# Reading the turned input before its norm factor is known, and scaling the products instead

## The edit

TensorE turns x itself, in four parts as each is added (or lands), into PSUM banks 2, 3, 6 and 7; hT_hi and hT_lo are made from that with the gains alone. ScalarE makes the first four chunks of hT_hi, VectorE the other four. The factor per token is worked out afterwards, behind the first two low parts of the second layer, and it scales what is read from the products: the token blocks on their way out of PSUM, cv the same, the gates inside the tanh, the logits of C by a factor per query, and ckT by a row of factors that one more product makes (a matrix of ones with a diagonal). The two evictions to ckT move from ScalarE to VectorE. The DMA issues at the start are in another order: x in two halves, of the small constants only the gains ahead of the weights. The first block's w_hi moves from GpSimd to ScalarE, and GpSimd issues its two loads first. In the second layer the first block is loaded in two pieces, and ScalarE may cast it one set of down products earlier.

```diff
+        def turned_x_of(k):
+
+            bank = (2 if k < 4 else 6) + k % 4 // 2
+            return ps[:, bank, (k % 2) * T:(k % 2 + 1) * T]
+
...
-            sp.dma_start(x[:], a["x"].rearrange("b (t p) d -> p (b t) d", p=P)).then_inc(x_in, 16)
-            sp.dma_start(cst[:, C_ID:C_ID + P], a["consts"][:, C_ID:C_ID + P]).then_inc(consts_in, 16)
-            sp.dma_start(small[:], a["small"].rearrange("l p n -> p l n")).then_inc(consts_in, 16)
+            sp.dma_start(cst[:, C_ID:C_ID + P], a["consts"][:, C_ID:C_ID + P]).then_inc(ident_in, 16)
+            for half in range(2):
+                c = slice(half * 512, half * 512 + 512)
+                sp.dma_start(x[:, :, c], a["x"].rearrange("b (t p) d -> p (b t) d", p=P)[:, :, c]).then_inc(x_in[half], 16)
+            sp.dma_start(small[:, 0, 0:KC], a["small"][0, :, 0:KC]).then_inc(gains_in, 16)
             stream = a["stream"]
             c = KC * width(0) // 2
             sp.dma_start(ring[:, 0, 0:c], stream[0, :, 0:c]).then_inc(first_in, 16)
             sp.dma_start(ring[:, 0, c:2 * c], stream[0, :, c:2 * c]).then_inc(slot_in[0], 16)
             sp.dma_start(cst[:, P:NCONST], a["consts"][:, P:NCONST]).then_inc(tables_in, 16)
+            sp.dma_start(small[:, 0, KC:NSMALL], a["small"][0, :, KC:NSMALL]).then_inc(small_in, 16)
+            sp.dma_start(small[:, 1, :], a["small"][1]).then_inc(small_in, 16)
...
+                    if i == 0:
+                        sp.dma_start(ring[:, s, 0:c], stream[l * PER_LAYER, :, 0:c]).then_inc(first_in, 16)
+                        sp.dma_start(ring[:, s, c:n], stream[l * PER_LAYER, :, c:n]).then_inc(slot_in[s], 16)
+                        continue
...
+                pool.dma_start(wup[:], a["up"][l]).then_inc(up_in, 16)
+                pool.dma_start(cbias[:].rearrange("p h t -> p (h t)"), a["rel"][l]).then_inc(cb_in, 16)
                 if not l:
                     rstd(l, 0)
-                    pool.wait_ge(first_in, at(first_in, 0, 1))
-                    pool.tensor_copy(part_of(w_hi, 0), raw_half(0)).then_inc(hi_made, 1)
-                pool.dma_start(wup[:], a["up"][l]).then_inc(up_in, 16)
-                pool.dma_start(cbias[:].rearrange("p h t -> p (h t)"), a["rel"][l]).then_inc(cb_in, 16)
+                low_part(l, 0)
+                low_part(l, 1)
                 if l:
                     rstd(l, 0)
-                    pool.wait_ge(xn_dve, at(xn_dve, l))
-                    low_part(l, 0)
-                else:
-                    low_part(0, 0)
-                for n in range(1, 2 * B_GL):
+                for n in range(2, 2 * B_GL):
                     low_part(l, n)
...
             def turn_norm(l):
 
-                pe.wait_ge(xn_act, at(xn_act, l))
-                pe.wait_ge(xn_dve, at(xn_dve, l))
-                for k in range(KC):
-                    for tt in range(TT):
-                        o = (k % 2) * T + tt * P
-                        ins = pe.transpose(ps[:, k // 2, o:o + P], xn[:, tt, k * P:(k + 1) * P], ident)
-                        if tt and k % 2:
-                            ins.then_inc(xnT_ps, 1)
+                for n, part in enumerate(ADDED):
+                    tt, half = part // 2, part % 2
+                    if l:
+                        pe.wait_ge(x_added, at(x_added, l - 1, 4 * NG + n + 1))
+                    else:
+                        pe.wait_ge(x_in[half], at(x_in[half], 0, 1))
+                    for k in range(4 * half, 4 * half + 4):
+                        ins = pe.transpose(turned_x_of(k)[:, tt * P:(tt + 1) * P], x[:, tt, k * P:(k + 1) * P], ident)
+                    ins.then_inc(xnT_ps, 1)
...
-                            if n < 2 and tt == 0 and i == 0:
+                            if n == 0 and tt == 0 and i == 0:
                                 pe.wait_ge(hT_act, at(hT_act, l, k + 1))
+                            if n == 1 and tt == 0 and i == 0:
+                                pe.wait_ge(hT_high, at(hT_high, l, k - 3))
                             if n < 2 and tt == 0 and h is hT_lo:
...
                 zdone = [1, 3, 8, 11]
+                pe.wait_ge(norm_row, at(norm_row, l, 2))
+                pe.wait_ge(z_act, at(z_act, l, zdone[2]))
+                pe.wait_ge(z_dve, at(z_dve, l, zdone[2]))
+                if not l:
+                    pe.wait_ge(tables_in, at(tables_in, 0, 1))
+                mm(ps[:, 0, 0:T], cst[:, C_ONE:C_ONE + P], diagonal).then_inc(row_ps, 1)
...
+                pe.wait_ge(row_sb, at(row_sb, l))
...
-                act.wait_ge(slot_in[s], at(slot_in[s], l, n // 2 // WAYS + 1))
+                if n:
+                    act.wait_ge(slot_in[s], at(slot_in[s], l, n // 2 // WAYS + 1))
+                else:
+                    act.wait_ge(first_in, at(first_in, l))
                 if n >= 2:
                     act.wait_ge(half_ps, at(half_ps, l, n - 1))
                 elif l:
-                    act.wait_ge(down_ps, at(down_ps, l - 1))
+                    act.wait_ge(down_ps, at(down_ps, l - 1, NG - 1))
                 copy(part_of(w_hi, n), raw_half(n)).then_inc(hi_made, 1)
...
             def turned_norm(l):
 
+                act.wait_ge(xnT_ps, at(xnT_ps, l, 2))
                 if not l:
-                    act.wait_ge(consts_in, at(consts_in, 0, 2))
-                for k in range(KC):
-                    act.wait_ge(xnT_ps, at(xnT_ps, l, k // 2 + 1))
-                    gain = small[:, l, S_GA + k:S_GA + k + 1]
-                    copy(hT_hi[:, k, :], ps[:, k // 2, (k % 2) * T:(k % 2 + 1) * T], gain).then_inc(hT_act, 1)
+                    act.wait_ge(gains_in, at(gains_in, 0, 1))
+                for k in range(4):
+                    copy(hT_hi[:, k, :], turned_x_of(k), small[:, l, S_GA + k:S_GA + k + 1]).then_inc(hT_act, 1)
+
+            def norm_squares(l):
+
+                for n, part in enumerate(ADDED):
+                    act.wait_ge(x_added, at(x_added, l, 4 * NG + n + 1))
+                    if n:
+                        act.wait_ge(norm_sums, squares_before(l + 1) + n)
+                    square(part, zf, norm_sums)
+
+            def norm_rows(l):
+
+                act.wait_ge(rstd_ready, at(rstd_ready, l, 1))
+                for tt in range(TT):
+                    copy(diagonal[:, tt * P:(tt + 1) * P], ident, st[:, 8 + tt:9 + tt]).then_inc(norm_row, 1)
+                copy(half_rstd, st[:, 8:10], 0.5).then_inc(norm_row, 1)
+                copy(query_rstd, st[:, 8:10], HD ** -0.5).then_inc(norm_row, 1)
...
             for l in range(L):
-                if not l:
+                if l:
+                    high_part(l, 0)
+                else:
                     for n in range(2):
                         square(n, junk[n], norm_sums)
-                act.wait_ge(rstd_ready, at(rstd_ready, l, 1))
-                copy(xn[:, 0, :], x[:, 0, :], st[:, 8:9]).then_inc(xn_act, 1)
-                if l:
-                    high_part(l, 0)
                 turned_norm(l)
                 if not l:
-                    act.wait_ge(hi_made, at(hi_made, 0, 1))
+                    high_part(l, 0)
                 high_part(l, 1)
+                if l:
+                    norm_squares(l - 1)
+                norm_rows(l)
 
                 def next_high(n):
                     high_part(l, n)
-                copy_tokens(act, l, 0, z_act, copy, next_high)
+                copy_tokens(act, l, 0, z_act, lambda out, in_: copy(out, in_, st[:, 8:9]), next_high)
+                if not l:
+                    act.wait_ge(small_in, at(small_in, 0, 2))
                 for n in range(4):
                     high_part(l, 2 * B_CQ + n + 2)
-                    act.wait_ge(half_ps, at(half_ps, l, 2 * B_CQ + n + 1))
-                    dst = (cqT if n < 2 else ckT)[:, 2 * (n % 2):2 * (n % 2) + 2, :]
-                    copy(dst, ps[:, 4 + n, :].rearrange("p (m t) -> p m t", m=2)).then_inc(c_sb, 1)
+                    if n < 2:
+                        act.wait_ge(half_ps, at(half_ps, l, 2 * B_CQ + n + 1))
+                        copy(cqT[:, 2 * n:2 * n + 2, :], ps[:, 4 + n, :].rearrange("p (m t) -> p m t", m=2)).then_inc(c_sb, 1)
                 high_part(l, 2 * B_CV + 2)
                 act.wait_ge(half_ps, at(half_ps, l, 2 * B_CV + 2))
                 for tt in range(TT):
-                    copy(cv[:, tt, :], ps[:, tt, :]).then_inc(c_sb, 1)
+                    copy(cv[:, tt, :], ps[:, tt, :], st[:, 8 + tt:9 + tt]).then_inc(c_sb, 1)
                 act.wait_ge(turn_ps, at(turn_ps, l, 3))
...
                                 act.wait_ge(logit_sb, at(logit_sb, l, 6))
+                            if n == 1:
+                                act.wait_ge(norm_row, at(norm_row, l))
                             act.activation(gate_tile(n // 2, tt), ps[:, GATE_BANKS[(n - 1 + tt) % 3], :],
-                                           ACT.Tanh, scale=0.5).then_inc(gate_sb, 1)
```

(168 more changed lines are left out.)

## The computation

```python
def rmsnorm(x, g):
    y = x * lax.rsqrt(jnp.mean(x * x, axis=-1, keepdims=True) + EPS)
    return y * g

for l in range(2):
    h = rmsnorm(x, attn_norm_g[l])
    z = h @ w_in[l]                       # 1024 -> 6408 columns
    (aq, ak, av, aiq, aik, aiw, bcq, bckv, bkr, cq, ck, cv, gl) = split_cols(z, IN_SIZES)
    # A: aq, ak, aiq, aik rotated; an indexer picks 64 keys per token; attention over them
    # B: rmsnorm(bcq) @ w_uq, rmsnorm(bckv) @ w_ukv, rotated parts; attention
    # C: attention of cq, ck, cv by chunks with a relative bias
    g = sigmoid(gl)
    mix = g[0] * (o_a @ w_proj_a[l]) + g[1] * (o_b @ w_proj_b[l]) + g[2] * (o_c @ w_proj_c[l])
    x = x + mix @ w_out[l]
    x = x + hier_moe(rmsnorm(x, ffn_norm_g[l]), ...)   # 32 experts, 2 per token
return rmsnorm(x, final_norm_g)
```

## Baseline

| | |
|---|---|
| median of 3 runs | 933.58 us (932.54 to 934.0) |
| the profiled execution | 934.24 us |
| its span | 932.4 us |
| PE busy | 837.3 us (90%) |
| DVE, ACT, POOL busy | 338.2, 285.8, 343.9 us |
| chain that ended last | PE 65%, DMA 24%, DVE 4%, POOL 2%, ACT 2% |

### One profiled run, no edit

How to read it: one execution, slowest core, us unless ns; L and a number is a source line. 1 busy time by engine, 2 the same in 40 slices (tenths; PEclk the granted TensorE clock), 3 DMA queues, 4 the chain that set the end, 5 groups by cost and what they waited for, 6 DMA issues and landing times.

```text
span 932.4 us, 11670 instructions
## 1 busy us (share of the span) xinstructions
PE 837.3 (90%) x4878; PEld 567.1 (61%) x4878; DVE 338.2 (36%) x631; ACT 285.8 (31%) x452; POOL 343.9 (37%) x104
## 2 busy tenths in 40 slices
PE   5999999999989878668889999999999998768885
PEld 4899788788854333323279987887888543233321
DVE  2168636515242222112220984553333322121113
ACT  4344555644310000000253456455443000000002
POOL 5888446678500000000078873466872000000000
PEclk9999999999999999889989999999999999999989
DMA  9864223459989999999985532244698899999995
GB/s 354 343 235 181 91 91 101 170 200 394 349 330 428 429 427 427 427 422 418 407 337 198 211 134 91 91 181 146 266 406 352 337 431 426 429 427 427 415 413 193
DMA packets 33945, 282.86 MB, mean 303 GB/s; under 512 B 2384, under 2 KB 2768, under 8 KB 20192
## 3 DMA queue, kind: packets, MB, share of 16 engines
q1 hardware_dynamic: 33136, 277.82, 74.1%
q0 software_dynamic: 752, 4.23, 1.3%
HBM read 280.99 MB, written 1.05 MB: 303 GB/s over the span
## 4 chain that ended last, share of the span: by engine, by line
PE 65%; DMA 24%; DVE 4%; POOL 2%; ACT 2%; SPq 1%; issue 1%; DVEq 0%; POOLq 0%; ACTq 0%
PE ps L694 61%; DMA ring<-in_stream 19%; DMA extra<-in_stream 5%; POOL w_lo L639 1%; DVE gates L1682 1%; PE ps L1097 1%; DVE xn L1734 1%; SPq L612 1%; DVE xn L1655 0%; SPq L602 0%; ACT ps L1351 0%; ACT w_hi L1261 0%; PE ps L742 0%; PE ps L758 0%; PE ps L841 0%
## 5 line engine op out<-in xcount | busy, mean ns | idle before, releaser
L639 POOL TENSOR_TENSOR w_lo<-ring,w_hi 128x2048 fp32r<-128x2048 f32 (+1 forms) x72 | 324.4, 4506 | 135.7 <-ACT w_hi L1261 135.2
L1261 ACT ACTIVATE w_hi<-ring 128x2048 fp32r<-128x2048 f32 (+1 forms) x71 | 132.7, 1870 | 141.1 <-PE ps L694 135.6
L694 PE MATMUL ps<-w_hi,hT_hi 128*128 128x512 f32 (+1 forms) x352 | 115.0, 391 | 0.0
L694 PE MATMUL ps<-w_hi,hT_lo 128*128 128x512 f32 (+1 forms) x352 | 111.2, 380 | 0.0
L694 PE MATMUL ps<-w_lo,hT_hi 128*128 128x512 f32 (+1 forms) x352 | 87.8, 380 | 1.5 <-POOL w_lo L639 1.5
L694 PE MATMUL ps<-ring,zkv 128*32 128x512 f32 x448 | 79.5, 604 | 8.5 <-ACT zkv L1261 6.2
L1866 DVE TENSOR_TENSOR x<-x,ps 128x512 f32<-128x512 f32 x56 | 38.5, 687 | 117.8 <-PE ps L694 116.7
L694 PE MATMUL ps<-gates,keysT 128*128 128x512 f32 x128 | 62.2, 613 | 18.9 <-ACT gates L1261 11.1
L694 PE MATMUL ps<-ring,gates 128*32 128x512 f32 x512 | 63.4, 646 | 16.9 <-DMA ring<-in_stream 16.9
L656 POOL DMA_DIRECT2D wup<-in_up x2 | 1.2, 612 | 205.8 <-PE ps L694 205.8
L686 POOL DMA_DIRECT2D ring<-in_final_gain x1 | 0.6, 617 | 205.7 <-PE ps L694 205.7
(11 more groups left out here) (226 smaller groups left out, 1155.5 us busy)
## 6 DMA issues: line engine op xcount, KB each, us to landing
ring<-in_stream SPq DMA_DIRECT2D x91, 2048.0 KB, 12.8
extra<-in_stream SPq DMA_DIRECT2D x32, 2048.0 KB, 24.0
ring<-in_stream SPq DMA_DIRECT2D x10, 1024.0 KB, 23.2
ring<-in_stream SPq DMA_DIRECT2D x4, 1552.0 KB, 21.4
wup<-in_up POOLq DMA_DIRECT2D x2, 1280.0 KB, 12.5
x<-in_x SPq DMA_DIRECT2D x1, 1024.0 KB, 4.9
cbias<-in_rel POOLq DMA_DIRECT2D x2, 512.0 KB, 16.8
out_dram<-gates SPq DMA_DIRECT2D x2, 512.0 KB, 2.8
```

The lines of the kernel that those rows point to most:

```text
L639: pool.tensor_tensor(part_of(w_lo, n), raw_half(n), part_of(w_hi, n).bitcast(F32), ALU.subtract).then_inc(lo_made, 1)
L694: return pe.matmul(out, lhsT, rhs, start=start, stop=stop)
L1261: return act.activation(out, in_, ACT.Copy, scale=scale)
```

## Expected

TensorE was taken to set the pace in both layers once projections run (5.4 us per half block against 4.6 for GpSimd's low part). Savings of 1.9 + 4.5 - 1.0 - 0.6 = 4.8 us; forecast 928.6 us, range 925.2 to 931.2.

## Timing with the edit

Run time went up by 0.63%.

The changed kernel takes 938.9 us (median of 5 runs, 937.68 to 939.67), the kernel before 933.58 us beside it (932.46 to 934.25). The ratio is 1.0063, 95% interval 1.005 to 1.0076. The profiled execution took 939.5 us, its span 937.4 us.

A forecast was written before the change was run, and what follows sets the result against it.

The forecast's parts named there:

- The boundary: Between the layers: turns of x follow the additions at once, first product near 467.5 to 469.3 instead of 473.3; net 4 to 5 us.
- The start: Ahead of the first projection: first low part starts near 12.2, TensorE takes it up near 16.8 instead of 18.66; 1.9 us gained.
- what is given back: Second layer's start: ScalarE is held until rstd, so the third block's low part can come about 1 us late.
- The added work: Factor-row product, about 0.5 us per layer, and two ckT products on VectorE, about 0.7 us each; charged 0.3 us per layer.
- The strongest way to the other side: In each layer VectorE's longer chain falls behind GpSimd once more, ahead of TensorE's turns; about 938 us; slower given 0.04.

## Looking back

### Why the prediction was wrong

The forecast was 928.6 us (925.2 to 931.2), faster by 4.8 us; measured were 938.9 us, slower by 5.3. The main cause: at the boundary between the layers TensorE had to take a jump of 4.4 us that had run beside the norm chain before, so taking the norm chain away shortened nothing; and at the start 4.4 us were lost, since 1.8 MB of other data was now loaded alongside the first weights, and x came later.

- **The boundary (4 to 5 us forecast, nothing gained): the step that failed, and the main cause.** The prediction said that the turns of x "follow the additions at once" when they no longer wait for the norm, at 0.12 us each. They waited 4.42 us for TensorE's own jump over its conditional part for surplus tokens, and took 0.22 us each after it. Before, that jump ran beside the norm chain: in the kernel before the turns waited 4.58 us, and that whole wait was read as the norm's. So taking the norm away shortened the gap between the last product of the first layer and the first of the second only from 7.87 to 7.73 us. With the jump left out on TensorE the changed kernel took 933.04 us instead of 938.9, the ratio to the kernel before fell from 1.0063 to 0.9995, the gap to 1.5 us, and the sixteen turns took 1.91 us instead of 3.56. With the flag still read but no jump the gap was 1.5 us as well, so it is the jump, not the flag. With the jump left out of the kernel before nothing measurable was gained (ratio 1.0006, 0.9997 to 1.0016).
- **The start (1.9 us gain forecast, 4.4 us lost): the second step that failed.** The prediction said that with "less data ahead" of the first block TensorE would take up its low part near 16.8 us; it took it up at 23.18, against 18.66 before. There was more data: GpSimd's loads of wup and cbias, 1.8 MB, were issued at 2.0 and 2.5 us instead of 12.9 and 13.5, and share the DMA engines with the first block. With these loads alone put back the first product came at 14.13 us instead of 17.48, and the kernel took 935.27 us (ratio 1.0038). With x loaded whole and first again as well, the first product came at 12.20 us and the ratio was 1.0011. The diff moved both loads above the wait they had stood behind, and the prediction counted that only as issue time saved on GpSimd. Even so mended, the start gained 0.44 us on the kernel before (the third half block at 25.61 against 26.05), not 1.9.
- **What the new load of x did, which the prediction did not see.** x was complete at 8.6 us instead of 5.7. ScalarE then waits for two signals in a row, and its table load of 1.28 us, which had run at 0.74 us, came to stand between the landing of x and the first square, at 8.62. With x whole and first, and one wait, it ran at 0.74 us again, and the third half block came 1.95 us earlier.
- **Nearly right: what is given back.** ScalarE held until rstd was expected to make the third half block's low part of the second layer about 1 us late. With the jump out it was 0.62 us of waiting, with the jump in 0.28.
- **The added work: right as far as the trace of the first layer shows.** The product for the row of factors, the copy of that row and the two products for ckT (together 1.29 us on VectorE) did not hold TensorE up there: the turns behind the projections came 4.40 us late, exactly as late as the third half block had been. In the second layer the lateness grew from 5.24 to 5.83 us between these two places, most of it (0.44) at the late low part. With the start mended and the jump in place the kernel stood at 1.0011 (1.0 to 1.0022), about 1 us (0 to 2) slower than before. No run shows what that last 1 us is.
- **The strongest way to the other side named the right time for the wrong reason.** It put 938 us on VectorE's chain falling behind GpSimd's low parts once more in each layer. That did not happen: in each layer VectorE had five operations of 4.6 to 4.8 us there, before and after. The loss lay in the start and in the jump, so the time was met by luck.
- **The sum.** 1.9 + 4.5 - 1.0 - 0.6 is 4.8, which from 933.58 gives 928.8 and not 928.6 us, and it takes 1.0 off a boundary term of "net 4 to 5" that was already called net. Neither matters beside the two steps above.

By the ratios: 1.0063 less 0.0025 (loads) less 0.0027 (x whole) less 0.0067 (jump) is 0.9944, or 928.4 us. That is a sum, not a run: all three together were not tried, and each difference is uncertain by about 2 us. That it lies near the forecast says little for the forecast, as the jump alone is worth 6.3 us of it, more than the 4.5 put on the boundary, and the start less than the 1.9.

### What to carry to other kernels

An engine can be held by two things at once, and the profile may name the wrong one: in the kernel before, the turns' row named xn, which had been there for 0.9 us, while the jump that held them is named nowhere. Before a chain is taken away, ask what else the waiting engine has to do in that stretch, a conditional part that is jumped over above all. A row that after the change says "issue" where it named a releaser before can be such a wait laid bare. At the start of a kernel, look at every load that is issued near the first weights, on whichever engine's queue it stands: here two issues moved up by 11 us, to save an engine about a microsecond, made the first product over 3 us later (17.48 against 14.13).

### What was not expected of the hardware

- A conditional jump on TensorE over 128 products and turns with their weight loads, taken while the DMA engines are fully busy, held it for 4.4 us, with one packet of the instruction queue moving meanwhile. Beside the norm chain of the kernel before it hardly showed: without it the gap between the layers was 0.9 us shorter in the trace, and the median the same. On ScalarE, at the same boundary, the next cast started 0.38 us after the last operation, with its own conditional part in between.
- With x in two halves and two waits in a row ahead of ScalarE's first operation, its table load (1.28 us) ran at 8.62 us, when the second half had landed; with x whole and one wait it ran at 0.74 us, before x was there. Whether the second wait or the halves do this is not shown.
- x in two halves of 512 KB landed 5.5 us after issue each (median), x whole after 4.9 us; the gains of 4 KB took 10.0 us with GpSimd's loads early and 6.1 us with them late.
- In this stretch of the start 1.8 MB issued by GpSimd delayed a block issued by SyncE. The Trainium skill, "DMA: Bandwidth & Descriptors", section "Issuing engines are not separate DMA queues", says that transfers of all issuing engines interleave on the same 16 DMA engines. The traces agree: the two 1 MB pieces of the first block landed 13.7 us after issue with these loads early, 8.9 us with them late.
- TensorE's turns at the boundary took 0.22 us each after 4.4 us of idling and 0.12 us each straight after products; the window of those turns shows a granted clock of 0.52 (475.7 to 479.2 us; 0.50 in the kernel before, 470 to 473.6 us), so that is the 1.2 GHz level against 2.4.
